# Streaming encoder layer: hi and lo weight parts in one buffer, element by element

### Which function is being tuned?

```python
def layer(x, st_a, st_b, st_f, norm1_g, w_in, b_gate, dw_a, b_dw_a, ln_a_g, ln_a_b, w_a_out,
          dw_b, w_b_out, w_o, norm2_g, w_up, dw_f, w_down):
    h = rms_norm(x, norm1_g)
    z = h @ w_in
    a_val, a_gate, b_g, c_g, b_val, gates = jnp.split(
        z, [D_A, 2 * D_A, 2 * D_A + D_B, 2 * D_A + 2 * D_B, 2 * D_A + 3 * D_B], axis=-1)
    u = a_val * jax.nn.sigmoid(a_gate)
    u, new_a = causal_dwconv(u, st_a, dw_a)
    u = jax.nn.silu(layer_norm(u + b_dw_a, ln_a_g, ln_a_b))
    y_a = u @ w_a_out
    v, new_b = causal_dwconv(c_g * b_val, st_b, dw_b)
    y_b = (b_g * v) @ w_b_out
    g = jax.nn.sigmoid(gates + b_gate)
    g_a, g_b = jnp.split(g, 2, axis=-1)
    x = x + (g_a * y_a + g_b * y_b) @ w_o
    h = rms_norm(x, norm2_g)
    f_gate, f_val = jnp.split(h @ w_up, 2, axis=-1)
    f_gate, new_f = causal_dwconv(f_gate, st_f, dw_f)
    x = x + (jax.nn.silu(f_gate) * f_val) @ w_down
    return x, new_a, new_b, new_f
```

### Which lines change?

The hi and lo parts of a weight block become one buffer whose last dimension is the part. The names w_hi, w_lo, wd_hi and wd_lo stay as views of it, so that neighbouring elements of one part lie 8 bytes apart instead of 4. All code that uses the names is as before; the bytes taken in all are the same.

```diff
-    w_hi, _ = place("w_hi", [P, 2, KD * P], F32R)
-    w_lo, _ = place("w_lo", [P, 2, KD * P], F32R)
+    w_parts, _ = place("w_parts", [P, 2, KD * P, 2], F32R)
+    w_hi, w_lo = w_parts[:, :, :, 0], w_parts[:, :, :, 1]
...
-    wd_hi, _ = place("wd_hi", [P, 2, D], F32R, mid_at + 4 * 2 * D)
-    wd_lo, _ = place("wd_lo", [P, 2, D], F32R, mid_at + 4 * 4 * D)
+    wd_parts, _ = place("wd_parts", [P, 2, D, 2], F32R, mid_at + 4 * 2 * D)
+    wd_hi, wd_lo = wd_parts[:, :, :, 0], wd_parts[:, :, :, 1]
```

### What does the profiler show before the change?

How to read it: one execution, slowest core, us unless ns; L and a number is a source line. 1 busy time by engine, 2 the same in 40 slices (tenths; PEclk the granted TensorE clock), 3 DMA queues, 4 the chain that set the end, 5 groups by cost and what they waited for, 6 DMA issues and landing times.

```text
span 1479.4 us, 20930 instructions
## 1 busy us (share of the span) xinstructions
PE 1456.1 (98%) x8774; PEld 1448.6 (98%) x8774; DVE 781.2 (53%) x744; ACT 308.7 (21%) x329; POOL 26.4 (2%) x57
## 2 busy tenths in 40 slices
PE   6999999999999999999999999999999999999997
PEld 6999999999999999999999999999999999999997
DVE  5575888755642225346635363545454535354545
ACT  5321111111252214134111111111111111101012
POOL 3000000000000000000000000000000000000001
PEclk9999999999999999999999999999999999999999
DMA  5111111111022222112202020201010101010103
GB/s 188 53 43 43 43 43 43 41 45 43 29 72 71 71 71 64 43 43 72 72 15 71 14 71 14 71 26 59 28 57 28 57 28 57 28 57 29 61 2 121
DMA packets 107898, 77.18 MB, mean 52 GB/s; under 512 B 2469, under 2 KB 101527, under 8 KB 107863
## 3 DMA queue, kind: packets, MB, share of 16 engines
q1 hardware_dynamic: 106631, 72.22, 15.6%
q10 hardware_dynamic: 1232, 4.46, 0.9%
HBM read 72.04 MB, written 4.63 MB: 52 GB/s over the span
## 4 chain that ended last, share of the span: by engine, by line
PE 98%; DVE 1%; DMA 0%; POOL 0%; ACT 0%; issue 0%; DVEq 0%; SPq 0%
PE X L400 48%; PE Y L400 47%; PE S L562 1%; DMA xr<-in_x_prompt 0%; PE S L510 0%; PE Y L455 0%; DVE out_rows L1336 0%; PE S L668 0%; PE S L528 0%; PE Y L668 0%; POOL stats L377 0%; PE S L455 0%; DVE h_lo L957 0%; ACT h_hi L717 0%; DVE res L1345 0%
## 5 line engine op out<-in xcount | busy, mean ns | idle before, releaser
L400 PE MATMUL X<-h_hi,w_hi 128*128 128x364 f32 (+1 forms) x1056 | 347.7, 329 | 2.6 <-issue 2.4
L400 PE MATMUL X<-h_lo,w_hi 128*128 128x364 f32 (+1 forms) x1056 | 348.3, 330 | 0.0
L400 PE MATMUL Y<-h_lo,w_hi 128*128 128x364 f32 (+3 forms) x1056 | 347.6, 329 | 0.0
L400 PE MATMUL Y<-h_hi,w_hi 128*128 128x364 f32 (+3 forms) x1056 | 347.3, 329 | 0.0
L400 PE MATMUL X<-h_hi,w_lo 128*128 128x364 f32 (+1 forms) x1056 | 346.9, 329 | 0.0
L400 PE MATMUL Y<-h_hi,w_lo 128*128 128x364 f32 (+3 forms) x1056 | 346.3, 328 | 0.0
L957 DVE TENSOR_TENSOR w_lo<-w_raw,w_hi 128x1024 fp32r<-128x1024 f32 (+1 forms) x104 | 118.7, 1142 | 415.5 <-ACT w_hi L704 415.5
L704 ACT ACTIVATE w_hi<-w_raw 128x1024 fp32r<-128x1024 f32 (+1 forms) x104 | 103.2, 993 | 798.7 <-PE Y L400 485.9
L400 PEld LDWEIGHTS X<-h_hi,w_hi 128*128 128x128 f32 x1056 | 199.1, 189 | 3.4 <-issue 2.8
L400 PEld LDWEIGHTS Y<-h_hi,w_hi 128*128 128x128 f32 x1056 | 198.5, 188 | 0.6 <-issue 0.5
L400 PEld LDWEIGHTS X<-h_hi,w_lo 128*128 128x128 f32 x1056 | 199.0, 188 | 0.0
(11 more groups left out here) (166 smaller groups left out, 1380.4 us busy)
## 6 DMA issues: line engine op xcount, KB each, us to landing
w_raw<-in_w_up SPq DMA_DIRECT2D x44, 512.0 KB, 3.7
w_raw<-in_w_in SPq DMA_DIRECT2D x36, 512.0 KB, 3.7
mid<-in_w_down SPq DMA_DIRECT2D x11, 1024.0 KB, 5.9
xr<-in_x_prompt SPq DMA_DIRECT2D x8, 512.0 KB, 3.8
xr<-in_x_prompt ACTq DMA_DIRECT2D x8, 512.0 KB, 4.3
w_raw<-in_w_o SPq DMA_DIRECT2D x8, 512.0 KB, 3.4
out_y_prompt<-out_rows SPq DMA_DIRECT2D x8, 512.0 KB
w_raw<-in_w_b_out SPq DMA_DIRECT2D x8, 256.0 KB, 2.6
```

The lines of the kernel that those rows point to most:

```text
L400: done = pe.matmul(dst, w, act[:, k, cols[0]:cols[1]], start=(first and p == 0), stop=(last and p == 2))
```

### How long did it take before?

| What | Before |
|---|---|
| time, median of 3 runs | 1480.91 us |
| span of the profiled execution | 1479.4 us |
| TensorE matmul (PE) busy | 1456.1 us, 8774 instructions |
| TensorE weight load (PEld) busy | 1448.6 us, 8774 instructions |
| VectorE (DVE) busy | 781.2 us |
| ScalarE (ACT) busy | 308.7 us |
| GpSimd (POOL) busy | 26.4 us |
| granted TensorE clock | 9 tenths or more in all 40 slices |

### Faster or slower?

New time over old: 1.0029, so close to no change.

The kernel after the change takes 1485.4 us (median of seven runs, 1484.67 to 1486.35) against 1481.42 us before, in runs beside each other: a ratio of 1.0029, 95% interval 1.0019 to 1.0040. It is 4.0 us slower. The profiled execution took 1484.67 us, its span is 1482.5 us.

What follows compares the result with a forecast made beforehand. The prediction took TensorE's matmul pace, 0.166 us each, to bound the kernel. With the weight load keeping its pace, the sum was about 0, plus up to 2 us at the start: 1481.5 us, range 1474 to 1580.

Steps and rivals of the forecast that it cites:

- a load half as long again: TensorE's weight load grows by half of the rise to 0.236 us, to 0.177 us, giving 1575 us.
- TensorE sets the end: TensorE is busy 1456.1 us in 8774 matmuls, and 98% of the chain that ended last is its own.
- the splits into hi and lo on ScalarE and VectorE are off the path: A w_lo pass takes 1142 ns, VectorE idles 415.5 us before these passes; even doubled, one fits under 72 matmuls, 12 us.
- The start: Only the first weight block's splits, at the kernel's start, are exposed: at most about 2 us.
- the load would stay hidden: TensorE's next weight load runs under the matmul before it; it may become 40% longer and stay hidden.
- I expect it to keep its pace, so the sum is about 0: TensorE's weight load, stepped by 8 bytes, keeps its pace; the sum is about 0, plus up to 2 us.
- The term of the weight load: Time added by TensorE's weight load reading at 8 bytes instead of 4: expected about 0.
- The rival: Stepped read doubles TensorE's load to 0.236 us; some 8500 products take 0.07 us more: about 2075 us; slower overall 0.36.
- The slack of 0.048 us: Under a 364-column matmul: 0.166 us per matmul minus at most 0.118 us for a load alone.

### Why was the prediction nearly right, and what it missed?

The prediction was 1481.5 us in a range of 1474 to 1580 us, with no difference beyond 0.2% as the likeliest case (0.59). 1485.4 us came, 0.29% over before (0.19% to 0.40%): the less likely case, slower (0.36). That the time fell within the range says little, since the range was made wide enough for a load half as long again.

- The main cause is the stepped read of TensorE's weight load. With it alone, and splits as before, the kernel took 1485.35 us; with the stepped splits alone, and contiguous loads, it took 1480.97 us; with the new place of the weights alone 1480.64 us.
- That TensorE sets the end held: 98% of the chain after the change too.
- That the splits into hi and lo on ScalarE and VectorE are off the path held: ScalarE became 9.7 us busier, and the kernel with the stepped splits alone kept its time. The start, where up to 2 us were allowed for the splits of the first block, lost nothing: TensorE's wait before its first weight product is 2.4 us in both traces.
- That the load would stay hidden held as well: it spans 195 ns where it spanned 188 ns, and still starts with the matmul before it. Matmuls of 322 columns start 149 ns apart over stepped loads, so a load takes at most that, and the others have 166 ns.
- The step that failed is "I expect it to keep its pace, so the sum is about 0". It took a hidden load for a free one. Under the stepped load the matmuls started 166.85 ns apart instead of 166.39 ns (3596 and 3606 of them in the same 600 us), and 0.46 ns times the 8496 matmuls of the weight products is 3.9 us. The term of the weight load was put at 0 and measured 4.0 us.
- The rival was a load of twice 0.118 us, too long for the 0.166 us of a matmul, and a time of about 2075 us. That is what a step of 16 bytes gave: 235 ns between matmuls and 2058.3 us. So the price of a load that sets the pace was worked out well. The slack of 0.048 us, within which a longer load was to cost nothing, was not tested: no run has a load known to lie between 0.118 and 0.235 us, and 4 us were lost while the load was hidden.

How a hidden load slows the stream was not shown. That the reads of the load and of the stream sometimes meet would fit: with the same loads the price went from 4.0 to 8.9 us when the streamed tiles began 8 bytes later, and from one kind of matmul to another it goes from a gain of 2.0 ns to a loss of 3.5 ns, nearly the same whether the kernels of before and after are compared or two that differ in the load's step alone. But a rule by the 16-byte boundary under the stream failed, and so did one by the number of columns, so the mechanism stays open.

### What carries over to other kernels?

Keep the weight operand of a matmul contiguous: a step of 8 bytes cost 0.3% here even though the load was hidden, 0.6% when the streamed tiles began 8 bytes later, and a step of 16 bytes made the load the bottleneck, 39%. Such a small price is a balance of gains and losses between single matmuls, so another layout may give another one. When a kernel is bound by the pace of one engine, count its instructions in a fixed stretch of both traces: a loss of 0.46 ns in 166 is invisible in any row of waits, but plain in the count. A layout that steps a rounding pass on ScalarE or VectorE may be free, as here, where both sat idle for hundreds of microseconds before these passes, while the same step on TensorE's side is not, so the two belong in separate experiments.

### What else the hardware showed

The start of a streamed tile seems to matter by itself. With h_hi, h_lo, q_hi and q_lo begun 8 bytes later, off a 64-byte boundary, and the weights contiguous, the kernel took 1489.87 us, 0.57% more (0.43% to 0.71%), and the 364-column matmuls started 168.43 ns apart instead of 167.16 ns. This is more than the change under study cost. The tiles laid out behind them moved by whole multiples of 64 bytes, and no run separates that from the 8 bytes.

ScalarE and VectorE took the 8-byte step differently: ScalarE's mean pass over a weight block, which writes at the step, grew from 993 to 1071 ns, 8%; VectorE's, which reads one input and writes at the step, took 1142 ns before and 1144 ns after.
